# Gates of three of six tiles moved between the up units of the next pair, and hidden sums in another order

**Trace summary.** The page is one execution under the profiler, slowest core; times in us unless marked ns, Lnnn a source line. Parts: engine busy times, 40 slices in busy tenths (PEclk is TensorE's granted clock), DMA queues, the critical chain, the costliest instruction groups (busy, mean ns, idle before and its releaser), DMA issues.

```text
span 763.4 us, 13025 instructions; the slowest of 8 cores (759.8 to 763.4 us)
## 1 busy us (share of the span) xinstructions
PE 707.4 (93%) x4340; PEld 431.7 (57%) x4340; DVE 483.5 (63%) x814; ACT 260.6 (34%) x455; POOL 238.8 (31%) x251
## 2 busy tenths in 40 slices
PE   4799999999799998999999989999999999877893
PEld 2345555545466665666666656666666666433451
DVE  3776778868744459557444785564449657856855
ACT  3536625421325541000444300036641000645563
POOL 4538334550005410000000000014600000697983
PEclk9999999999999999999999999999999999988998
DMA  8996000035309853876666648766565666102235
GB/s 165 214 190 196 30 1 1 2 56 97 75 6 165 146 106 73 139 137 119 111 118 115 114 91 151 126 118 110 106 111 111 113 108 111 24 0 57 90 114 201
DMA packets 20145, 78.55 MB, mean 103 GB/s; under 512 B 1936, under 2 KB 12048, under 8 KB 13552
## 3 DMA queue, kind: packets, MB, share of 16 engines
q0 software_dynamic: 9888, 62.15, 45.9%
q1 hardware_dynamic: 10192, 15.57, 6.1%
HBM read 129.56 MB, written 8.59 MB: 181 GB/s over the span
## 4 chain that ended last, share of the span: by engine, by line
PE 75%; DVE 10%; issue 6%; POOL 4%; ACT 3%; DMA 1%; POOLq 0%; DVEq 0%; ACTq 0%; SPq 0%
PE ps L370 28%; PE ps L410 20%; PE ps L326 13%; PE ps L351 7%; DVE arena L680 3%; PE ps L426 3%; DVE arena L709 1%; DVE arena L727 1%; POOL arena L532 1%; PE ps L360 1%; POOL arena L1414 1%; DVE arena L720 1%; DVE arena L659 1%; DMA arena<-xt 1%; ACT arena L1110 1%
## 5 line engine op out<-in xcount | busy, mean ns | idle before, releaser
L370 PE MATMUL ps<-arena 128*128 128x344 bf16 (+1 forms) x1536 | 229.6, 312 | 2.4 <-DVE arena L652 2.4
L410 PE MATMUL ps<-arena 128*128 128x344 bf16 (+1 forms) x1344 | 198.9, 311 | 8.2 <-DVE arena L720 8.2
L370 PEld LDWEIGHTS ps<-arena 128*128 128x128 bf16 x1536 | 150.7, 98 | 81.5 <-issue 5.3
L1167 ACT ACTIVATE arena<-arena 128x344 bf16<-128x344 f32 (+1 forms) x192 | 92.6, 490 | 255.4 <-DVE arena L659 255.3
L410 PEld LDWEIGHTS ps<-arena 128*128 128x128 bf16 x1344 | 130.9, 98 | 75.7 <-issue 10.2
L659 DVE TENSOR_SCALAR arena<-ps 128x344 f32<-128x344 f32 (+1 forms) x192 | 99.2, 518 | 114.3 <-ACT arena L1167 85.8
L326 PE MATMUL ps<-arena 128*128 128x416 bf16 (+1 forms) x640 | 122.1, 341 | 6.0 <-DMA arena<-w_in 4.0
L532 POOL TENSOR_TENSOR arena<-arena 128x832 f32<-128x832 f32 (+5 forms) x70 | 101.8, 1469 | 31.6 <-ACT arena L1110 27.6
L326 PEld LDWEIGHTS ps<-arena 128*128 128x128 bf16 x640 | 62.2, 98 | 59.5 <-issue 10.3
L1110 ACT ACTIVATE arena<-arena 128x1664 f32<-128x1664 f32 (+2 forms) x38 | 56.7, 1512 | 87.6 <-DVE arena L720 64.9
L720 DVE TENSOR_TENSOR arena<-arena,ps 128x344 f32<-128x344 f32 (+1 forms) x84 | 43.2, 514 | 62.5 <-PE ps L410 62.0
(11 more groups left out here) (75 smaller groups left out, 491.6 us busy)
## 6 DMA issues: line engine op xcount, KB each, us to landing
arena<-w_up POOLq DMA_DIRECT2D x24, 1024.0 KB, 9.6
arena<-w_down POOLq DMA_DIRECT2D x24, 1024.0 KB, 9.4
yt<-arena SPq DMA_DIRECT2D x16, 416.0 KB, 2.6
arena<-xt SPq DMA_DIRECT2D x6, 832.0 KB, 8.1
arena<-w_in POOLq DMA_DIRECT2D x8, 512.0 KB, 19.7
arena<-w_out POOLq DMA_DIRECT2D x2, 1024.0 KB, 38.6
arena<-w_gate POOLq DMA_DIRECT2D x1, 2048.0 KB, 15.6
arena<-xt SPq DMA_DIRECT2D x4, 432.0 KB, 7.9
```

The source lines that it names most:

```text
L370: mm = h.matmul(ps[:, 0:MS[m]], lhsT=w[:, k, c % 4 * 128:c % 4 * 128 + 128], rhs=hm(m)[:, k, :], start=(k == 0), stop=(k == 7))
L410: mm = h.matmul(ps[:, 0:n], lhsT=w[:, k, :], rhs=f[:, k, :], start=(first and k == 0), stop=(k == 15), skip_group_check=not first)
L1167: h.activation(out=FB_(p, c % 2, half)[:, c // 2, :], in_=TMP[u % 6][:, 0:n], func=AF.Square).then_inc(f_done, 1)
```

**Old kernel.**

| | before |
|---|---|
| time, median of three runs | 764.2 us (763.96 to 764.41) |
| the profiled execution | 764.97 us, span of its slowest core 763.4 us |
| spans of the eight cores | 759.8 to 763.4 us |
| PE busy | 707.4 us (93%) |
| DVE busy | 483.5 us (63%) |
| ACT busy | 260.6 us (34%) |
| POOL busy | 238.8 us (31%) |
| granted TensorE clock of the slowest core | 0.982 of full speed |

**Computes.**

```python
def _layer(...):
    ...                                  # mixers: x = x + concat(a, b) @ W_out
    f = relu(_rms(x, g_mlp) @ w_up)      # 1024 -> 4096
    x = x + (f * f) @ w_down             # 4096 -> 1024
    x = x + (p @ w_ple) * sigmoid(_rms(x, g_ple) @ w_ple_gate)   # 256 -> 1024, 1024 -> 1024
# after the only layer: y = _rms(x, g_final)
```

**Patch.** The gates work on the six tiles of the pairs. The gates of tiles 0 and 1 are placed between up units 14 to 29 of the second pair, those of tile 2 between up units 14 to 21 of the third, one output block after each unit; their norms, scalings and stores go with them. Tiles 3, 4 and 5 keep their gates behind the last product. The gate weights are loaded three times in four parts, twice into the halves of the hidden buffers that are still free then. The sums of hidden units are formed in the order T3, T2, T1, T4, from other operands with the same results: T3 (odd less even units of the second tile) in three of its four parts during the up units, T2 as T3 plus the even units of the first tile, and T1 behind the first product.

```diff
 NORMS = ((0, 0), (1, 0), (2, 0), (3, 0), (4, 0), (0, 1), (1, 1), (2, 1), (3, 1), (4, 1), (5, 1),
...
+         (0, 2), (1, 2), (0, 3), (1, 3), (2, 2), (3, 2), (2, 3), (4, 2), (5, 2), (3, 3), (4, 3))
 NI = {tg: m for m, tg in enumerate(NORMS)}
...
+
+GATES_IN = ((), (0, 1), (2,))
+GATES_AT = 14
...
+    WG = [[vbf(o, 2048).rearrange("p (c k n) -> p c k n", c=2, k=KD) for o in os_] for os_ in (FH, [win_o + 4096 * i for i in range(4)])]
+    TMG = [vf32(o + 4096, MM) for o in FH]
 
...
 
 
...
+
+        def gate(m, d):
+            embed(m, d)
+            ps = bank(("g", m, d), [(g_sig, 8 * m + d + 1)])
+            at = [p for p in range(PAIRS) if m in GATES_IN[p]]
+            pe.wait_ge(gate_in[d // 2], 16 * (at[0] if at else PAIRS))
+            w = WG[0 if at else 1][d // 2]
             for k in range(KD):
-                pe.wait_ge(gh_done, KD * t + k + 1)
-                m = h.matmul(ps[:, 0:TS[t]], lhsT=wgate[:, k, d * 128:(d + 1) * 128], rhs=HG[t][:, k, :], start=(k == 0), stop=(k == 7))
-            m.then_inc(g_mm, 1)
+                pe.wait_ge(gh_done, KD * m + k + 1)
+                mm = h.matmul(ps[:, 0:MS[m]], lhsT=w[:, d % 2, k, :], rhs=hg(m)[:, k, :], start=(k == 0), stop=(k == 7))
+            mm.then_inc(g_mm, 1)
 
         def quarter(ps, q):
...
                 up(UPP * p + v)
                 if p == 0 and v in (28, 42, 56):
                     total({28: 3, 42: 4, 56: 5}[v], 1)
-                if p == 2 and v in (22, 36, 50):
-                    total({22: 0, 36: 1, 50: 2}[v], 2)
+                if GATES_IN[p]:
+                    if v in (9, 13):
+                        total(2 * p - 2 + (v == 13), 2)
+                    g = v - GATES_AT
+                    if 0 <= g < 8 * len(GATES_IN[p]):
+                        gate(2 * p - 2 + g // 8, g % 8)
+                    if v in (38, 47)[:len(GATES_IN[p])]:
+                        m = 2 * p - 2 + (v == 47)
+                        total(m, 3)
+                        kept.add(BANK["n", m, 3])
+                    if v == 56:
+                        for m in GATES_IN[p]:
+                            kept.discard(BANK["n", m, 3])
             for i, j in DORD:
                 product(p, i, j)
 
-        for t in range(NT):
+        for m in (3, 4, 5):
             for d in range(KD):
-                gate(t, d)
-                if (t, d) == (0, 6):
-                    total(3, 2)
-                if (t, d) == (1, 4):
+                gate(m, d)
+                if (m, d) == (3, 5):
                     total(4, 2)
-                if t >= 2 and d == 7:
-                    kept.discard(BANK["n", t - 2, 3])
-                if t and d == 6:
-                    total(t - 1, 3)
-                    kept.add(BANK["n", t - 1, 3])
-        ps = bank(("n", L, 3), [])
+                if (m, d) == (4, 3):
+                    total(5, 2)
+                if m == 5 and d == 7:
...
-                a, b = FB_(p, 0, 1), FB_(p, 0, 0)
+            v.wait_ge(f_done, UPP * (p + 1) if j in (1, 4) else UI[p, 8 * q + 7, 1] + 1)
+            if j == 3:
+                a, b = FB_(p, 1, 1), FB_(p, 0, 1)
             elif j == 2:
-                v.wait_ge(t_sum[1], 4 * p + q + 1)
-                v.wait_ge(u_mm, UPP * (p + 1))
-                a, b = FB_(p, 1, 1), TB(p, 1)
-            elif j == 3:
-                v.wait_ge(t_sum[1], 4 * p + q + 1)
-                a, b = FB_(p, 1, 1), FB_(p, 0, 1)
+                v.wait_ge(t_sum[3], 4 * p + q + 1)
+                v.wait_ge(u_mm, UPP * (p + 1) - (4 if q < 2 else 0))
+                a, b = TB(p, 3), FB_(p, 0, 0)
             else:
                 v.wait_ge(t_sum[2], 4 * p + q + 1)
-                v.wait_ge(nsum, NI[5, 1])
-                a, b = FB_(p, 1, 0), TB(p, 2)
-            h.tensor_tensor(out=TB(p, j)[:, ks, :], in0=a[:, ks, :], in1=b[:, ks, :], op=ALU.subtract).then_inc(t_sum[j], 1)
+                v.wait_ge(nsum, NI[((5, 1), (1, 3), (2, 3))[p]])
+                a, b = FB_(p, 1, 1) if j == 1 else FB_(p, 1, 0), TB(p, 2)
...
+                    m, two = 2 * p - 2, len(GATES_IN[p]) == 2
+                    if 11 <= u < 15 or (two and 17 <= u < 21):
+                        for k in range(2):
+                            gh(m + (u >= 17), 2 * (u - (17 if u >= 17 else 11)) + k)
+                    g = u - GATES_AT - 1
+                    if 0 <= g < 8 * len(GATES_IN[p]):
+                        g_prod(m + g // 8, g % 8)
+                    if 40 <= u < 44 or (two and 49 <= u < 53):
+                        for k in range(2):
+                            y(m + (u >= 49), 2 * (u - (49 if u >= 49 else 40)) + k)
+                if u in (22, 38, 54):
+                    hidden_sum(p, 3, u // 16 - 1)
                 if u == 58:
                     weight_sum(p, 0, 3)
-                if u in (57, 59, 60):
-                    hidden_sum(p, 1, {57: 0, 59: 1, 60: 2}[u])
-                    hidden_sum(p, 3, {57: 0, 59: 1, 60: 2}[u])
...
-                if u == 62:
+                if u == 60:
                     weight_sum(p, 0, 2)
-            for q in range(3):
-                hidden_sum(p, 2, q)
-            hidden_sum(p, 1, 3)
+                if u in (61, 62):
+                    hidden_sum(p, 2, u - 61)
+            hidden_sum(p, 3, 3)
+            hidden_sum(p, 2, 2)
             hidden_sum(p, 2, 3)
             last_pair = p + 1 == PAIRS
             for i, j in DORD:
                 d_add(p, i, j)
                 if (i, j) == (0, M1):
-                    hidden_sum(p, 3, 3)
+                    hidden_sum(p, 1, 0)
                     weight_sum(p, 0, 1)
+                    hidden_sum(p, 1, 1)
                 if (i, j) == (0, M2):
...
+                    hidden_sum(p, 1, 3)
+                if (i, j) == (1, M1):
                     weight_sum(p, 0, 4)
+                if (i, j) == (0, M6):
                     hidden_sum(p, 4, 0)
-                if (i, j) == (1, M1):
                     hidden_sum(p, 4, 1)
-                if (i, j) == (0, M6):
+                if (i, j) == (0, M5):
                     hidden_sum(p, 4, 2)
-                if (i, j) == (0, M5):
                     hidden_sum(p, 4, 3)
                 if i and j == M2:
                     weight_sum(p, i, 4)
@@ -1017,42 +1060,46 @@
...
                             xh(2 * p + 2 + q // 8, q % 8)
 
-        for t in range(NT):
-            for d in range(KD):
-                if t in (1, 2) and d >= 2:
-                    gh(t + 2, d - 2)
-                if t == 0:
-                    gh(2, d)
-                if t >= 2:
-                    y(t - 2, d)
-                g_prod(t, d)
-                if t == 0 and d in (1, 2):
-                    adder(v, h, 3, 2, d - 1, 0)
-                if t == 0 and d in (5, 6):
-                    adder(v, h, 4, 2, d - 5, 0)
-            if t in (1, 2):
-                gh(t + 2, 6)
-                gh(t + 2, 7)
-        n = TS[L]
+        adder(v, h, 4, 2, 0, 0)
+        adder(v, h, 4, 2, 1, 0)
+        for d in range(KD):
+            if d == 7:
+                gh(4, 0)
+                gh(4, 1)
+            g_prod(3, d)
+            if d in (4, 5):
+                adder(v, h, 5, 2, d - 4, 0)
+        for k in range(2, KD):
+            gh(4, k)
...
+                        for half in range(2):
+                            squares(m + (v == 4), 2, half)
+                    if v in (10, 14):
+                        root(m + (v == 14), 2)
+                    g = v - GATES_AT - 1
+                    if 0 <= g < 8 * len(GATES_IN[p]):
+                        sigmoid(m + g // 8, g % 8)
+                    if v in (39, 48)[:len(GATES_IN[p])]:
+                        root(m + (v == 48), 3)
+                    if v in (31, 40)[:len(GATES_IN[p])]:
+                        for half in range(2):
+                            squares(m + (v == 40), 3, half)
 
         for half in range(2):
-            squares(3, 2, half)
-        for t in range(L):
+            squares(4, 2, half)
+        for m in (3, 4):
             for d in range(KD):
-                sigmoid(t, d)
-                if t == 0 and d in (2, 3):
...
+                sigmoid(m, d)
+                if m == 3 and d in (2, 3):
+                    squares(5, 2, d - 2)
+                if (m, d) == (3, 6):
                     root(4, 2)
-                if t and d == 1:
-                    squares(t - 1, 3, 1)
-                if d == 6:
-                    squares(t, 3, 0)
-                if t and d == 7:
...
+
+            p.wait_ge(d_mm, nth(p_ - 1, NI4 - 1, (M1, M2, M7, M3)[i]))
+            h.dma_start(out=WG[0][i], in_=w_gate[i].rearrange("p (c k n) -> p c k n", c=2, k=KD)).then_inc(gate_in[i], 16)
 
         def add(t, c, k, sample=False):
...
-        load(28)
-        norm_adds(0, 2, *ALLP)
-        load(2)
-        norm_adds(1, 2, *ALLP)
-        load()
-        norm_adds(2, 2, *ALLP)
-        load(8)
+        load(7)
+        for p_ in range(1, PAIRS):
+            load(2)
```

(169 more changed lines are left out.)

166 lines of the change are left out of this document (72 added, 94 removed).

**Estimate beforehand.** TensorE was taken to bound the kernel where work is added, not in the tail: 764.2 us + 37 added - 53 from the tail - 3 for early sums = 745, plus 2 for new waits, gives 747 us, range 739 to 757.

**After the run.** Run time went up by 0.72%.

| | before | after |
|---|---|---|
| time, median | 764.3 us (763.96 to 764.5) | 769.7 us (768.95 to 770.68) |
| ratio of after to before | | 1.0072, 95% interval 1.0055 to 1.009 |
| span of the slowest core in the profiled execution | 763.4 us | 768.7 us |
| PE busy | 707.4 us | 710.5 us |
| POOL busy | 238.8 us | 249.2 us |

The change made the kernel 5.4 us slower; 747 us was forecast, with 739 to 757 as the range. The comparisons leave disturbed runs out, so where a median of an experiment and its ratio to the kernel before differ a little, the ratio is the number to read.

What follows compares the result with a forecast made beforehand.

Steps and rivals of the forecast that it cites:

- TensorE bounds the middle and not the tail: Up units and products: TensorE has no idle time in products, 276 matmuls in 40.00 us; it does not bound the tail.
- the 37 forecast: Up stages: three moved tiles, 240 matmuls or 35 us at 145 ns, with three final totals add 37 us.
- Two us for new waits in the middle: Added to the sum of 745: 2 us for new waits where relus, scalings and gates meet.
- The tail falls from 116 to 63 us: Behind the last product: 36 + 4 + 5 + 18 = 63 us, 53 fewer than 115.6.
- Sixteen us for norm and scaling of which twelve are covered: Tail, tile 4: squares, adds, root and scaling need about 16 us, covered for 12, so 4 us lost.
- GpSimd's five us in the tail: Last two tiles: GpSimd's 22 additions of 0.98 us and some 16 us of norm sums put on about 5 us.
- Three us for the early sums: Turn from up units to products: 2.8 us idle, one to two won per pair, 3 us in all.
- The slower outcome at 770 us: Gates hold up the up units, 10 us per pair, and the tail can't hide norms, 10 us; slower had 0.05.

**Why the prediction was wrong.**

**The main cause.** The kernel is 5.4 us slower because the moved gates put more time into the middle, the up units and products, where TensorE is already full, than they take from the tail, the gates and the last norm behind the last product. The new order of the hidden sums alone gave 755.4 us, 9 us under before; with the gates moved too it is 769.7, 14.3 us more. Against the kernel with the new order alone, the stages from the second pair's up units on grew by 52.9 us, and the tail shrank from 115.4 to 78.3, by 37.1. The tail gave back little but the matmuls that left it, and the middle took, beside them, 13.1 us of new waits.

**TensorE bounds the middle and not the tail: right.** Before, 276 matmuls fill 40 us of a product stage with no idle time, and each moved matmul cost its full price. A block, the ten matmuls of an embedding projection and its gate, takes 1.46 us on the smaller tiles, 24 of them 35 us. With four further totals (the matmuls that sum a norm), 2.6 us, about 38 us of work went in, near the 37 forecast. TensorE's busy time in these stages rose by 39.8 us.

**Two us for new waits in the middle: far too small.** The sum added 2 us for waits where relus, scalings and gates meet. They were 13.1 us, 9.3 of them at totals of norms that TensorE reached before GpSimd had summed. With those totals moved one to four up units later, and one ring load with them, the 9.3 fell to 1.1 us and the kernel took 765.2, about 5 us less. With the 39.8 us of busy time the waits make the whole 52.9.

**The tail falls from 116 to 63 us: the step that failed most.** It fell to 78.3. The forecast was 36 us of matmuls, 4 for a norm not covered, 5 for GpSimd and 18 for the drain, the stretch behind the last gate. Before, with 40 blocks of 1.77 us, 45.6 us of the tail were something else than gates, and the forecast let 27 of them stand; after, with 24 blocks of 1.46 us, 43.3 were left. So the tail gave back the matmuls and hardly anything of its waits, its low clock and its drain. The trace has 10.4 us of waits for the scalings of tiles 4 and 5 alone, and two spells at a granted clock of 0.50, the 1.2 GHz level. Each came after some us in which TensorE was mostly idle (busy 3.55 of 10.00 us and 2.76 of 6.70); two blocks in each spell cost 5.5 us instead of 2.9, 5 us more in both spells together. The drain was 19.6 us. With the scalings of tiles 4 and 5 left out and their gates reading a ready tile, the tail took 65.6 us and the kernel 758.8: the uncovered norm and scaling, with the low clock behind them, cost 10 to 13 us.

**Sixteen us for norm and scaling of which twelve are covered: mis-sized.** It was 24 us. The norm of tile 4 alone ended 15 us after the last product (690.4 to 705.8 us), and its eight scalings took almost 9 us more, to 714.6, since six of them ran beside GpSimd at 1.07 us each where one takes 0.57 alone. TensorE waited 7.1 us for those of tile 4 and 3.3 us for those of tile 5, to which the forecast gave no wait. With GpSimd's additions narrowed from 344 to 8 columns the median scaling fell from 1.10 to 0.57 us, but single ones beside the sums for the norms stayed at up to 1.95, and TensorE still waited 8.5 us in place of 10.4. Of the 10.4 us, 2.2 stand before the first scaling of tile 4, which is the norm, and 8.2 between one scaling and the next. The Trainium skill, in "SBUF — State Buffer", section "SBUF: two separate sides", says that VectorE and GpSimd share one pair of ports under an exclusive lock, which a VectorE operation with both inputs in SBUF contends for. The trace agrees that they contend: the scaling reads two SBUF tiles and slows down beside GpSimd's additions, while VectorE's products, with one input in PSUM, stayed at 0.52 us throughout. It doesn't show a lock held for a whole instruction: one after the other a scaling (0.57) and an addition (0.91) would take 1.48 us, and side by side the two went on at 1.07 and 1.18 us each.

**GpSimd's five us in the tail: not the cost that came.** The forecast read GpSimd's pace before, busy 87.6 of 116.4 us, as what holds the tail, and as a cost that would go with the tiles. That it paced the tail before is read from the trace; no run tested it. After, it was busy 45.5 of 78.3 us, and narrowing its additions took 2 to 3.6 us off the tail and nothing clear of noise off the kernel (769.1 us). In the kernel without the scalings it came next, with a wait of 4 us. The chain of norm, root and scalings stood ready to take its place. With the gates of tile 2 put back into the tail the waits for scalings fell to 0.4 us, but waits for roots, a product and a load came instead, the tail took 87.1 us, and the kernel still took 765.2 us. The table load ahead of each root is a part of that chain; the trace has it at 1.28 us. The Trainium skill, in "ScalarE: Activation LUTs", section "What ACT_TABLE_LOAD costs", gives about 1.28 us for the load and adds 1.38 for a drain; the trace agrees with the load, and between its end and the next activation it shows 0.02 us and no drain.

**Three us for the early sums: right in direction, too small.** The new order gave 9.1 us alone: 2.8 or 2.9 in each of three stretches of products, all of the 2.8 us of idle time that was read from one of them. The forecast took one to two of the 2.8 per pair as won, and in its sum the lower end.

**The slower outcome at 770 us, with a chance of 0.05.** The time is that number, but in part by luck. It was told as 10 us for each pair with gates and 10 in the tail, and from the sum of 745 these make 775. Its cause for the middle was late ring loads and shared buffers, and of the 13.1 us of waits there 0.7 was for a load. Its cause for the tail, norms that three tiles can't hide, is the one that the runs show, at 15 us (78.3 against 63) in place of 10.

**What to carry to other kernels.**

Work moved from a stage with idle time into one that is saturated costs its full price there. Here the tail gave back about the matmuls that left it (37.1 us for 35.8), and less for the third of the moved tiles (9 us for 11.7), so any new wait in the saturated stage was a loss. Such a move pays only if the waits of the stage that it leaves shrink too; list what each wait of that stage hangs on, and ask which of the moved work was covering it. Where a norm follows a norm, the number of tiles whose input is ready beforehand is the cover, and scalings behind the norm belong to the chain. In a mixed stage, place a total by when the slow engine's sums end, not by a count of units taken over from elsewhere, and time the two parts of a change apart: here one was worth 9 us and the other cost 14.

**What the runs showed of the hardware that was not expected.**

- VectorE's scaling of 344 columns with two SBUF inputs takes 0.57 us alone and had a median of 1.10, at most 1.94 us, beside GpSimd's additions; GpSimd's additions also went from 0.91 to 1.18 us there, while VectorE's products, with one input in PSUM, stayed at 0.52 us. With GpSimd's additions cut to 8 columns the median was 0.57 us.
- A tail whose TensorE work was cut from 71 to 35 us did not spend less time at the lower clock: the granted clock was 0.89 over the 116.4 us before and 0.80 over the 78.3 us after, which between the levels of 0.5 and 1 is an estimated 26 and 31 us (twice 0.11 of 116.4, twice 0.20 of 78.3). Of the 31, about 11 lie behind the last gate (0.73 over 19.8 us), where TensorE has little left to do.
